# Eight modulation sums over partitions made by GpSimd instead of TensorE, in a one-core decoder layer

## The chip, the cores and the metric

The kernel runs on one core of a Trainium2 chip. A core has TensorE (PE, matmuls into PSUM; PEld is its weight load), VectorE (DVE), ScalarE (ACT), GpSimd (POOL) and SyncE (SP, which issues most transfers here), and sixteen DMA engines that serve all queues. The metric is the device time of one execution in microseconds; beside it stands the profile of one execution.

## The reference

One layer of a decoder trunk for 256 tokens of width 2048, in float32. A conditioning vector `c` gives six modulation rows, shift, scale and gate for each of two sub-layers:

```python
mod = silu(c) @ w_ada[l] + b_ada[l]                    # (2048) @ (2048 x 12288)
sh1, sc1, gt1, sh2, sc2, gt2 = split(mod, 6)
h = rmsnorm(x, g_pre_mix) * (1 + sc1) + sh1
y = token_mixer(h, ...)       # gated linear attention and block attention, merged, then @ w_o
x = x + gt1 * rmsnorm(y, g_post_mix)
h = rmsnorm(x, g_pre_ffn) * (1 + sc2) + sh2
y = conv_ffn(h, ...)          # up projection, width-3 convolution, gelu gate, down projection
x = x + gt2 * rmsnorm(y, g_post_ffn)
```

## The kernel before

**Matmuls.** Each weight tile of 128x2048 is loaded by SP into one of four slots of `raw`. ACT rounds it into `hi` (line 450), DVE makes the remainder `lo = raw - hi` (`split_lo`, line 751, in the up projection line 1193), and PE multiplies `hi` with the activations' two parts and `lo` with their first part. ACT and DVE work three tiles ahead of PE; a slot is loaded again when PE's `used` says so. All of this follows one fixed order of tiles, which each engine has as its own program: 33 gate-stage tiles, 4 heads of 12 (each `I`, step `n`), 16 merge tiles, 16 tiles of the output projection `w_o` (`kt`), 22 passes of 4 tiles of the up projection, 44 tiles of the down projection.

**Modulation.** The product with `w_ada` is not made by matmuls. DVE multiplies a slab of it by a column of `silu(c)` and accumulates over 16 units, so that each partition holds a part of the sum; what remains is a sum over the 128 partitions. The first shift and scale are made in the gate stage (`head_unit`, line 761, `first_sums`). The other four rows come in eight parts of 1024 columns. POOL loads one unit of 128x1024 after the other into the two slots of `ada` (line 436), always waiting until the unit two before is used, and DVE accumulates it into `acc_a` or `acc_b` (`ada_unit`, lines 775 and 780; `row_unit`, line 1162, in the up projection). Parts 0 to 3 are the second shift and scale, parts 4 and 5 the first gate, 6 and 7 the second gate. DVE's units stand at fixed places of its program, one or two behind each split (`UNITS_3`, `UNITS_H`, `UNITS_L`, `UNITS_M`), and DVE, which works in order, waits there for the load.

**The eight sums.** PE makes them. For parts 0 to 3, behind tile `n == 5` of head `I`, eight matmuls with a column of ones give eight columns in PSUM bank 6 (line 1434); DVE copies them into `mods` (line 1009). For parts 4 to 7 `row_sums` (line 1487) multiplies by a matrix of ones, two matmuls of 512 columns, so that every partition gets the whole row; DVE's `gate_row` (line 1050) multiplies the row in PSUM into `G1` or `G2`. Parts 4 and 5 are summed behind tiles 0 and 2 of the output projection, parts 6 and 7 in passes 8 and 17 of the up projection. `zero_acc` clears an accumulator for the next part, and POOL loads the bias into its first partition (`bias_row`).

**Around it.** In a head, DVE makes the operands `Mb` of the Gram products from `qk` and `eb` (lines 917 and 918), the first two at step 2; PE takes the first behind tile `n == 3`. In the merge stage DVE makes remainders of the branch outputs (`branch_lo`, line 953, into `og_om`), which PE's merge tiles wait for. The last merge, transposed by PE (`merged_T(3)`), stands between tiles 1 and 2 of the output projection; its remainders (`merged_lo(3)`, line 1030) are waited for behind tile 2. In the up projection DVE ends each half pass with the convolution (lines 1179 and 1185) and, in the second, the product into `aT` (line 1190), and PE waits for that (`conv_done`) before it uses the same PSUM banks one pass later.

Of the kernel before, what the change touches and what calls it, by code (L numbers as in the profile page):

```python
# [12 lines left out]
P = 128  # L13
# [3 lines left out]
def layer_kernel(nc, x, c, w_ada, b_ada, g_pre_mix, w_in, w_alpha_up, b_alpha, g_gla_head, w_gla_out,  # L17
# [80 lines left out]
    out_v = out[0].rearrange("(t p) d -> p t d", p=P)  # L98

    ctx = ExitStack()  # L100
    with ctx:
# [91 lines left out]
        def sems(names):  # L193
# [10 lines left out]
        unit_done, ada_used, acc_zero, mod_done, mods_ready, part_read = sems(  # L204
            "unit_done ada_used acc_zero mod_done mods_ready part_read")
# [19 lines left out]
        g_done, g_ready = sems("g_done g_ready")  # L225
# [146 lines left out]
        def _(pool):  # L372
# [41 lines left out]

            pool.wait_ge(mod_done, 4)
            for u in range(8 * KT):
                part, t = divmod(u, KT)
                if u == 4 * KT - 2:
                    bias_row(4, acc_a)
# [16 lines left out]
                pool.dma_start(ada[:, u % 2, :], wada[:, t, PART_COL[part]:PART_COL[part] + 1024]).then_inc(ada_in[u % 2], 16)  # L436

# [298 lines left out]
        def _(dve):  # L736
# [29 lines left out]
            def ada_unit():  # L766
# [5 lines left out]
                if t == 0 and part < 4:  # L772
                    if part >= 2:
                        dve.wait_ge(mod_done, 4 + part - 1)
# [8 lines left out]
            def zero_acc(part):  # L783
                dve.memset((acc_b if part == 5 else acc_a)[:, :], 0.0).then_inc(acc_zero, 1)
# [170 lines left out]
            for I in range(HEADS):  # L955
                for n in range(HEAD_N):
# [50 lines left out]
                    if n == 6:  # L1007
                        dve.wait_ge(mod_done, 4 + I + 1)
                        dve.tensor_copy(modsf[:, M_SH2 * KT + 8 * I:M_SH2 * KT + 8 * I + 8], ps[:, 6, 0:8]).then_inc(part_read, 1)
# [40 lines left out]
            def gate_row(k, G, bank, sem_in):  # L1050
# [3 lines left out]
                dve.tensor_tensor(G[:, cs], ps[:, bank:bank + 2, :].rearrange("p b n -> p (b n)"), G[:, cs], ALU.mult).then_inc(g_ready, 1)  # L1054
# [110 lines left out]
            def up_pass(i, last=False, row=None, sums=None, tasks=(1, 3)):  # L1165

                for n in range(4):
# [28 lines left out]
                    if sums is not None and n == 2:  # L1196
                        gate_row(sums - 4, G2, 4 if sums == 6 else 6, g2_in)
# [10 lines left out]
            with dve.Fori(18, UP_ITERS - 1) as i:  # L1208
# [27 lines left out]
        def _(pe):  # L1236
# [163 lines left out]
            for I in range(HEADS):  # L1400
                for n in range(HEAD_N):
# [26 lines left out]
                    if n == 5:  # L1428
# [185 lines left out]
```

## Time and profile before

| | us |
|---|---|
| median of 3 runs | 1492.04 (1488.78 to 1494.1) |
| the profiled execution | 1490.43 |
| its span | 1488.4 |
| PE busy in it | 1442.5 |
| DVE busy | 1106.7 |
| ACT busy | 701.6 |
| POOL busy | 89.4 |

The span reaches from the first to the last instruction. Busy time of PE is modelled: matmuls are pipelined, and a busy PE need not be at its peak. A timeline row gives the start and the time in us, the engine, the line, the operation, what it writes and reads, how many instructions were joined to one row, and in brackets how long the engine had been idle before and which instruction ended that. DMA issues are not counted as busy.

### The profile page before, as it was taken

The numbers are of one execution on the slowest core, as the hardware profiler recorded it, in microseconds if no ns is written. First come the engines' busy times: TensorE is split into PE (matmuls) and PEld (weight loads), VectorE is DVE, ScalarE is ACT, GpSimd is POOL, SyncE is SP. The second block draws the span as 40 slices with busy tenths as digits, with TensorE's granted clock in tenths as the row PEclk, the third lists the DMA queues.
The fourth block names the chain that finished last, engine by engine and source line by source line (L and its number), as shares of the span: only waits on it lengthen the run. The fifth ranks groups of instructions, "written<-read, shape, count | busy, mean of one in ns | idle before, by whom it ended". The sixth has DMA issues, their size and how long they took to land.

```text
span 1488.4 us, 19888 instructions
## 1 busy us (share of the span) xinstructions
PE 1442.5 (97%) x7418; PEld 1233.7 (83%) x7418; DVE 1106.7 (74%) x1125; ACT 701.6 (47%) x707; POOL 89.4 (6%) x177
## 2 busy tenths in 40 slices
PE   2999999999999999999899999999999999999998
PEld 2788788888888888878788888888888888888886
DVE  5999878889898987865588777777777666555445
ACT  4444343353545456424564544554544555334443
POOL 4000001110101010100000000000000000000000
PEclk9999999999999999999999999999999999999999
DMA  9999879897979877876466777676775655555553
GB/s 362 387 378 367 272 233 324 258 310 255 305 260 306 273 250 250 300 253 233 154 214 234 234 237 229 208 239 221 246 239 170 198 181 192 192 197 197 188 193 127
DMA packets 235815, 367.05 MB, mean 247 GB/s; under 512 B 11487, under 2 KB 161505, under 8 KB 234994
## 3 DMA queue, kind: packets, MB, share of 16 engines
q1 hardware_dynamic: 215824, 294.69, 59.6%
q0 software_dynamic: 18848, 69.23, 13.4%
q10 hardware_dynamic: 1090, 2.40, 0.4%
q8 instruction: 36, 0.59, 0.2%
q14 instruction: 17, 0.14, 0.0%
HBM read 364.18 MB, written 2.10 MB: 246 GB/s over the span
## 4 chain that ended last, share of the span: by engine, by line
PE 81%; DVE 8%; DMA 6%; issue 3%; ACT 2%; SPq 0%; DVEq 0%
PE ps L1238 81%; DMA ada<-in_w_ada 3%; DVE acc L761 2%; DVE acc_a L780 1%; DVE lo L751 1%; DMA adar<-in_w_ada 1%; DMA raw<-in_w_in 1%; DVE GA L871 1%; ACT hi L450 1%; DMA raw<-in_w_o 0%; DVE x L1086 0%; DMA raw<-in_w_down 0%; ACT junk L618 0%; DVE acc_b L780 0%; PE ps L1457 0%
## 5 line engine op out<-in xcount | busy, mean ns | idle before, releaser
L1238 PE MATMUL ps<-hT,hi 128*128 128x512 f32 x1936 | 465.7, 393 | 0.0
L1238 PEld LDWEIGHTS ps<-hT,hi 128*128 128x128 f32 x1936 | 356.3, 188 | 71.0 <-issue 1.0
L450 ACT ACTIVATE hi<-raw 128x2048 fp32r<-128x2048 f32 x116 | 222.1, 1916 | 288.3 <-DMA raw<-in_w_in 193.3
L751 DVE TENSOR_TENSOR lo<-raw,hi 128x2048 fp32r<-128x2048 f32 x117 | 267.2, 2286 | 63.6 <-ACT hi L450 63.4
L1238 PEld LDWEIGHTS ps<-hT,lo 128*128 128x128 f32 x1936 | 248.2, 191 | 9.4
L1238 PE MATMUL ps<-hT,lo 128*128 128x256 f32 x1936 | 251.1, 283 | 0.0
L1193 DVE TENSOR_TENSOR lo<-raw,hi 128x2048 fp32r<-128x2048 f32 x88 | 199.1, 2290 | 32.2 <-ACT hi L709 32.0
L1238 PE MATMUL ps<-hi,hT 128*128 128x512 f32 x768 | 188.8, 399 | 2.5 <-DVE hT L830 2.5
L1238 PE MATMUL ps<-hi,asp 128*128 128x512 f32 x704 | 175.8, 389 | 0.0
L1238 PEld LDWEIGHTS ps<-hi,hT 128*128 128x128 f32 x768 | 145.9, 192 | 33.2 <-issue 2.6
L709 ACT ACTIVATE hi<-raw 128x2048 fp32r<-128x2048 f32 x88 | 166.0, 1906 | 11.5 <-DMA raw<-in_w_up 10.1
L1238 PEld LDWEIGHTS ps<-hi,asp 128*128 128x128 f32 x704 | 132.1, 188 | 27.4
L1217 DVE TENSOR_TENSOR lo<-raw,hi 128x2048 fp32r<-128x2048 f32 x40 | 91.7, 2292 | 49.5 <-ACT hi L722 49.5
L436 POOL DMA_DIRECT2D ada<-in_w_ada x128 | 67.8, 529 | 885.3 <-DVE acc_a L1162 295.6
L1238 PE MATMUL ps<-lo,asp 128*128 128x512 f32 x352 | 96.2, 389 | 0.1
L1238 PE MATMUL ps<-lo,hT 128*128 128x512 f32 x384 | 94.8, 389 | 0.0
L687 ACT ACTIVATE cv<-ps 128x512 f32<-128x512 f32 x44 | 26.4, 600 | 138.0 <-PE ps L1238 138.0
L761 DVE SCALAR_TENSOR_TENSOR acc<-adar,scol,acc 128x1024 f32<-128x1024 f32 x60 | 77.0, 1283 | 11.0 <-DMA adar<-in_w_ada 7.2
L1238 PEld LDWEIGHTS ps<-lo,hT 128*128 128x128 f32 x384 | 72.1, 188 | 15.0
L1238 PEld LDWEIGHTS ps<-lo,asp 128*128 128x128 f32 x352 | 66.0, 188 | 14.3 <-DVE lo L751 0.6
L698 ACT ACTIVATE asp<-aT 128x256 fp32r (+1 forms) x44 | 18.0, 416 | 124.7 <-PE ps L1238 124.7
L722 ACT ACTIVATE hi<-raw 128x2048 fp32r<-128x2048 f32 x40 | 76.0, 1901 | 0.0
(202 smaller groups left out, 1269.5 us busy)
## 6 DMA issues: line engine op xcount, KB each, us to landing
raw<-in_w_up SPq DMA_DIRECT2D x176, 512.0 KB, 4.4
raw<-in_w_in SPq DMA_DIRECT2D x162, 512.0 KB, 5.7
ada<-in_w_ada POOLq DMA_DIRECT2D x128, 512.0 KB, 4.9
raw<-in_w_down SPq DMA_DIRECT2D x88, 512.0 KB, 4.3
adar<-in_w_ada SPq DMA_DIRECT2D x64, 512.0 KB, 9.4
raw<-in_w_o SPq DMA_DIRECT2D x32, 512.0 KB, 4.8
raw<-in_w_gla_out SPq DMA_DIRECT2D x16, 512.0 KB, 4.9
raw<-in_w_moba_out SPq DMA_DIRECT2D x16, 512.0 KB, 5.1
```

What stands on the lines that cost most here:

```text
L436: pool.dma_start(ada[:, u % 2, :], wada[:, t, PART_COL[part]:PART_COL[part] + 1024]).then_inc(ada_in[u % 2], 16)
L450: act.activation(hi[:, w % 4, :], raw[:, w % 4, :], ACT.Copy).then_inc(hi_done, 1)
L687: act.activation(cv[:, :, :], ps[:, 2 * g:2 * g + 2, TOK:], ACT.Copy).then_inc(cross5, 1)
L698: act.activation(asp[:, k, 0:TOK], aT[:, ds(kt, 1), :], ACT.Copy).then_inc(a_hi, 1)
L709: act.activation(hi[:, w % 4, :], raw[:, w % 4, :], ACT.Copy).then_inc(hi_done, 1)
L722: act.activation(hi[:, (w + 3) % 4, :], raw[:, (w + 3) % 4, :], ACT.Copy).then_inc(hi_done, 1)
L751: dve.tensor_tensor(lo[:, w % 4, :], raw[:, w % 4, :], hi[:, w % 4, :].bitcast(F32), ALU.subtract).then_inc(lo_done, 1)
L761: ins = dve.scalar_tensor_tensor(a, adar[:, u % 8, :], scol[:, t:t + 1], a, ALU.mult, ALU.add)
L780: ins = dve.scalar_tensor_tensor(acc[:, :], ada[:, u % 2, :], scol[:, t:t + 1], acc[:, :], ALU.mult, ALU.add)
L1193: dve.tensor_tensor(lo[:, k, :], raw[:, k, :], hi[:, k, :].bitcast(F32), ALU.subtract).then_inc(lo_done, 1)
L1217: dve.tensor_tensor(lo[:, k, :], raw[:, k, :], hi[:, k, :].bitcast(F32), ALU.subtract).then_inc(lo_done, 1)
L1238: return pe.matmul(out_, lhsT, rhs, start=start, stop=stop)
```

## The change

All eight sums are made by GpSimd's `partition_all_reduce`, in place in `acc_a` or `acc_b`, after which every partition holds the whole row. POOL issues the sum of a part behind the load of unit 1 of the next part. For parts 0 to 3 POOL then writes one partition's row to a DRAM tensor and, one load later, waits for that write and reads it back as eight columns of `mods`. PE's column and row sums go, with the waits for them; DVE's copies of columns go. `gate_row` reads the accumulator in SBUF and moves to tiles 3 and 6 of the output projection and to passes 9 and 19 of the up projection; part 7 starts one pass later. DVE waits for the columns (`part_in`) before it overwrites an accumulator, and before it makes the second scale, which moves from tile 4 to tile 8. On PE four row tiles (not three) precede `merged_T(3)`'s use, and the transposes move from behind tile 1 to behind tile 2.

```diff
+    part_rows = nc.dram_tensor("part_rows", [4, 1024], F32, kind="Internal").ap()
 # POOL
+            def sum_rows(part, acc):
+                pool.wait_ge(ada_used, KT * part + KT)
+                pool.partition_all_reduce(acc[:, :], acc[:, :], P, bass.bass_isa.ReduceOp.add).then_inc(row_sum, 1)
+                if part < 4:
+                    pool.wait_ge(row_sum, part + 1)
+                    pool.dma_start(part_rows[part:part + 1, :], acc[0:1, :]).then_inc(row_out, 16)
+
+            def row_columns(part):
+                pool.wait_ge(row_out, 16 * (part + 1))
+                pool.dma_start(modsf[:, M_SH2 * KT + 8 * part:M_SH2 * KT + 8 * part + 8],
+                               part_rows[part].rearrange("(k p) -> p k", p=P), allow_slow_non_contiguous=True).then_inc(part_in, 16)
             for u in range(8 * KT):
                 part, t = divmod(u, KT)
+                if t == 2 and part:
+                    sum_rows(part - 1, acc_b if part in (2, 4, 6) else acc_a)
+                if t == 3 and 0 < part < 5:
+                    row_columns(part - 1)
...
+            sum_rows(7, acc_a)
 # DVE
                 if t == 0 and part < 4:
                     if part >= 2:
-                        dve.wait_ge(mod_done, 4 + part - 1)
+                        dve.wait_ge(part_in, 16 * (part - 1))
...
             def zero_acc(part):
+                if part < 6:
+                    dve.wait_ge(part_in, 16 * (part - 1))
+                else:
+                    dve.wait_ge(g_ready, part - 5 if part == 6 else 3)
...
-                    if n == 6:
-                        dve.wait_ge(mod_done, 4 + I + 1)
-                        dve.tensor_copy(modsf[...], ps[:, 6, 0:8]).then_inc(part_read, 1)
...
-                dve.wait_ge(g_done, k + 1)
+                dve.wait_ge(row_sum, 4 + k + 1)
-                dve.tensor_tensor(G[:, cs], ps[:, bank:bank + 2, :]..., G[:, cs], ALU.mult).then_inc(g_ready, 1)
+                dve.tensor_tensor(G[:, cs], acc[:, :], G[:, cs], ALU.mult).then_inc(g_ready, 1)
             for kt in range(KT - 3):
-                if kt == 0:
-                    gate_row(0, G1, 4, g1_in)
                 split_lo(W_WO + kt + 3)
                 if kt == 0:
                     merged_lo(3)
-                    gate_row(1, G1, 4, g1_in)
-                if kt == 2:
+                if kt == 3:
+                    gate_row(0, G1, acc_a, g1_in)
+                if kt == 4:
                     zero_acc(6)
-                if kt == 4:
+                if kt == 6:
+                    gate_row(1, G1, acc_b, g1_in)
+                if kt == 8:
+                    dve.wait_ge(part_in, 64)
...
-            up_pass(8, sums=6)
-            with dve.Fori(9, 17) as i:
-                up_pass(i, row=(7, 9))
-            up_pass(17, sums=7)
+            up_pass(8)
+            up_pass(9, sums=6)
+            with dve.Fori(10, 18) as i:
+                up_pass(i, row=(7, 10))
+            up_pass(18)
+            up_pass(19, sums=7)
 # PE
-                    if n == 5:
-                        pe.wait_ge(ada_used, KT * I + KT)
-                        for j in range(8):
-                            ins = mm(ps[:, 6, j:j + 1], acc[:, P * j:P * (j + 1)], ones[:, 0:1])
...
-            def row_sums(acc, bank):
-                for b in range(2):
-                    ins = mm(ps[:, bank + b, :], ones[:, :], acc[:, 512 * b:512 * (b + 1)])
...
-                if kt < 3:
+                if kt < 4:
                     one_row_tile(k, mT[:, kt, :], kt == 0, False, 0, W_WO + kt + 1)
-                if kt == 0:
-                    row_sums(acc_a, 4)
-                if kt == 1:
-                    merged_T(3)
                 if kt == 2:
-                    row_sums(acc_b, 4)
-                    pe.wait_ge(mt_ready, 4)
-                    one_row_tile(W_WO % 4, mT[:, 0, :], True, False, 1, W_WO + 1, (2, 3))
-                    one_row_tile(W_WO % 4, mT[:, 0, :], True, False, 1, W_WO + 1, (0, 1)).then_inc(used, 1)
-                    for j in (1, 2):
+                    merged_T(3)
+                    one_row_tile(W_WO % 4, mT[:, 0, :], True, False, 1, W_WO + 1, (0, 1))
+                if kt == 3:
+                    pe.wait_ge(mt_ready, 4)
+                    one_row_tile(W_WO % 4, mT[:, 0, :], True, False, 1, W_WO + 1, (2, 3)).then_inc(used, 1)
+                    for j in (1, 2, 3):
                         one_row_tile((W_WO + j) % 4, mT[:, j, :], False, False, 1, W_WO + j + 1).then_inc(used, 1)
```

## Rows read from the trace of the kernel before

**Rows 1.** the page's busy time of each engine, share of the span, instructions

```profile
PE 1442.5 (97%) x7418; PEld 1233.7 (83%) x7418; DVE 1106.7 (74%) x1125; ACT 701.6 (47%) x707; POOL 89.4 (6%) x177
```

**Rows 2.** head stage stretch: us, busy of PE, PEld, DVE, ACT, POOL; clock, DMA

```profile
330.00:480.00 150.00, 149.36 (x837) 130.81 (x836) 131.75 (x180) 68.35 (x81) 18.45 (x36) 1.00 0.87 280
```

**Rows 3.** PE's sums by shape (busy us, mean ns), then timeline rows

```profile
L1238 PE MATMUL ps<-ones,acc_a 128*128 128x1 f32 x32 | 3.7, 245 | 0.0
L1238 PE MATMUL ps<-acc_a,ones 128*128 128x512 f32 x12 | 5.7, 598 | 0.8 <-DVE GA L1022 0.8
...
351.26 1.84 PE L1238 MATMUL ps<-ones,acc_b 128*128 128x1 f32 x16
352.97 3.92 PE L1238 MATMUL ps<-hi,hT 128*128 128x512 f32 x16
...
644.90 1.96 PE L1238 MATMUL ps<-acc_a,ones 128*128 128x512 f32 x4 [0.81 <-DVE GA L1022]
```

**Rows 4.** DVE's residual step (ns min/median/max), and the timeline of GpSimd's copy

```profile
L1086 DVE SCALAR_TENSOR_TENSOR x<-yt,stat,x x2: 745/1560/2376, 737.6 to 738.2; 128x512 f32<-128x512 f32 x2
...
737.59 2.46 POOL L429 CAST hi<-raw 128x2048 fp32r<-128x2048 f32 x1 [59.65 <-DMA raw<-in_w_up]
```

**Rows 5.** second head, timeline: GpSimd's load, two DVE steps, PE's Gram product

```profile
330.87 0.53 POOL L436 DMA_DIRECT2D ada<-in_w_ada  x1 [0.86 <-DVE acc_b L780]
...
332.81 0.63 DVE L941 SCALAR_TENSOR_TENSOR tg<-tg,grt 128x512 f32<-128x512 f32 x1
...
338.15 0.28 DVE L918 TENSOR_TENSOR Mb<-qk,eb 128x128 f32<-128x128 f32 x1
...
338.98 0.39 PE L1238 MATMUL ps<-Mb 128*128 128x128 f32 x2
```

**Rows 6.** third head, timeline: DVE's accumulations and their waits, PE's Gram product

```profile
405.27 0.75 DVE L775 TENSOR_SCALAR acc_b<-ada,scol 128x1024 f32<-128x1024 f32 x1 [0.63 <-DMA ada<-in_w_ada]
...
407.95 1.28 DVE L780 SCALAR_TENSOR_TENSOR acc_b<-ada,scol,acc_b 128x1024 f32<-128x1024 f32 x1 [1.93 <-DMA ada<-in_w_ada]
...
417.69 0.49 PE L1238 MATMUL ps<-Mb 128*128 128x128 f32 x2 [0.64 <-DVE Mb L918]
```

**Rows 7.** timeline of DVE at the entry of the fourth head

```profile
477.18 1.28 DVE L780 SCALAR_TENSOR_TENSOR acc_a<-ada,scol,acc_a 128x1024 f32<-128x1024 f32 x1 [0.52 <-DMA ada<-in_w_ada]
479.33 1.29 DVE L780 SCALAR_TENSOR_TENSOR acc_a<-ada,scol,acc_a 128x1024 f32<-128x1024 f32 x1 [0.87 <-DMA ada<-in_w_ada]
```

**Rows 8.** first head, timeline: DVE's split, PE's remainders of that tile

```profile
266.81 2.28 DVE L751 TENSOR_TENSOR lo<-raw,hi 128x2048 fp32r<-128x2048 f32 x1
...
278.85 1.98 PE L1238 MATMUL ps<-lo,hT 128*128 128x512 f32 x8
```

**Rows 9.** merge stage, timeline: DVE's step and remainder, PE's tile

```profile
560.79 0.63 DVE L941 SCALAR_TENSOR_TENSOR tg<-tg,grt 128x512 f32<-128x512 f32 x1
...
564.06 1.23 DVE L953 TENSOR_TENSOR og_om<-oo,og_om 128x1024 fp32r<-128x1024 f32 x1 [1.13 <-ACT og_om L536]
...
567.63 3.92 PE L1238 MATMUL ps<-hi,og_om 128*128 128x512 f32 x16
```

**Rows 10.** output projection, timeline: DVE's last unit, two row tiles of PE

```profile
649.26 1.28 DVE L780 SCALAR_TENSOR_TENSOR acc_b<-ada,scol,acc_b 128x1024 f32<-128x1024 f32 x1
...
660.65 1.98 PE L1238 MATMUL ps<-hi,mT 128*128 128x512 f32 x8
...
663.38 1.98 PE L1238 MATMUL ps<-hi,mT 128*128 128x512 f32 x8
```

**Rows 11.** up projection, timeline: DVE's convolution and product, PE's row sum

```profile
928.60 0.98 DVE L1179 SCALAR_TENSOR_TENSOR cv<-up,cols,cv 128x256 f32<-128x256 f32 x2 [0.93 <-ACT cv L691]
...
931.41 0.69 DVE L1190 TENSOR_TENSOR aT<-cv,ub 128x512 f32 x1 [0.81 <-ACT cv L695]
...
937.20 1.88 PE L1238 MATMUL ps<-acc_a,ones 128*128 128x512 f32 x4
```

**Rows 12.** the page's DMA queue: packets, MB, share of 16 engines

```profile
q1 hardware_dynamic: 215824, 294.69, 59.6%
```

More of the change, by code:

```diff
@@ L202, in layer_kernel @@
         pool_step, dve_step, act_step, conv_step = sems("pool_step dve_step act_step conv_step")
[L204 to L205 removed]
+        unit_done, ada_used, acc_zero, mod_done, mods_ready = sems(
+            "unit_done ada_used acc_zero mod_done mods_ready")
         scol_ready, xsq, xsqrt, xn_ready, colsT, cols_read = sems("scol_ready xsq xsqrt xn_ready colsT cols_read")
@@ L1196, in up_pass @@
                     if sums is not None and n == 2:
-                        gate_row(sums - 4, G2, 4 if sums == 6 else 6, g2_in)
+                        gate_row(sums - 4, G2, acc_a, g2_in)
                         if sums == 6:
@@ L1203, in _ @@
                 up_pass(i, row=(6, 0))
-            up_pass(8, sums=6)
-            with dve.Fori(9, 17) as i:
-                up_pass(i, row=(7, 9))
-            up_pass(17, sums=7)
-            with dve.Fori(18, UP_ITERS - 1) as i:
+            up_pass(8)
[4 more added lines that the diff above has]
+            up_pass(19, sums=7)
+            with dve.Fori(20, UP_ITERS - 1) as i:
                 up_pass(i)
@@ L1427, in _ @@
                         gram(I, n - 3)
-                    if n == 5:
+                    if n == 9:
+                        pe.wait_ge(evac, 5 * I + 4)
                         if I:
                             pe.wait_ge(om_f, I)
-                        pe.wait_ge(ada_used, KT * I + KT)
-                        acc = acc_b if I % 2 else acc_a
-                        for j in range(8):
-                            ins = mm(ps[:, 6, j:j + 1], acc[:, P * j:P * (j + 1)], ones[:, 0:1])
-                        ins.then_inc(mod_done, 1)
-                    if n == 9:
-                        pe.wait_ge(evac, 5 * I + 4)
-                        pe.wait_ge(part_read, I + 1)
                         for hd in range(2):
@@ L1545, in h2_is_ready, with up_pass @@
                     pe.wait_ge(h2_ready, {0: 3, 4: 4, 8: 7, 12: 8}[k])
-            def up_pass(i, sums=None, order=range(4)):
+            def up_pass(i, order=range(4)):
                 for p_, n in enumerate(order):
@@ L1554, in up_pass @@
                                   None if order == range(4) else h2_is_ready).then_inc(used, 1)
-                    if sums is not None and n == 1:
-                        pe.wait_ge(ada_used, KT * sums + KT)
-                        row_sums(acc_a, 4 if sums == 6 else 6)
             up_pass(0, order=UP_FIRST)
-            with pe.Fori(1, 8) as i:
-                up_pass(i)
-            up_pass(8, 6)
-            with pe.Fori(9, 17) as i:
-                up_pass(i)
-            up_pass(17, 7)
-            with pe.Fori(18, UP_ITERS) as i:
+            with pe.Fori(1, UP_ITERS) as i:
                 up_pass(i)
```

17 lines of the change are left out of this document (4 added, 13 removed).

## The prediction, made before the changed kernel ran

> **What bounds the kernel now.** I read the page's busy shares first. TensorE (PE) is busy for 97% of the span, VectorE (DVE) for 74%, GpSimd (POOL) for 6% [rows 1]. An average says nothing of a stage, so the stages come next. From 330 to 480 us, inside the head stage, PE is busy 149.36 of 150 us, DVE 131.75 of 150, and the DMA engines 0.87 of the time [rows 2]. PE sets the pace there, and DVE has hardly 12% to spare. So I looked for where DVE arrives only just in time: at the first Gram product of a head. In the second head DVE's `Mb` is ready at 338.15 + 0.28 = 338.43 and PE takes it at 338.98 [rows 5]. In the third PE waits 0.64 us for it, at 417.69 [rows 6]. Between DVE's entry of a head and PE's fourth tile of it, a delay of DVE is a delay of PE of nearly the same size. This is what the change is weighed against.
>
> **What is removed, and its worth.** PE loses eight sums, all on the path of the busy engine. The column sums are 3.7 us busy for the two out of `acc_a` and as much for the two out of `acc_b`; three row sums are 5.7 us, so all four 7.6 [rows 3]. Together 15.0 us. Matmuls overlap: a column sum starts at 351.26 and is 1.84 us busy, but the tile behind it starts at 352.97, after 1.71 [rows 3]. So 15.0 x 1.71 / 1.84 = 13.9 us. One row sum of the output projection also waits 0.81 us for a product of the last merge [rows 3], and in the new order PE has three row tiles to do before it needs that product. Gain: 13.9 + 0.8 = 14.7 us. DVE's four copies of 128x8 out of PSUM go too, which I count at nothing. The gate rows are read from SBUF in place of PSUM and stand behind later tiles; the gates are first used behind the whole output projection (or the whole second half), which covers that. Without the cover each would cost about what DVE's accumulation on the same 128x1024 does, 1.28 us [rows 10].
>
> **What is added on GpSimd: eight sums over the partitions of 128x1024.** No row shows that instruction. GpSimd's one large copy runs 2.46 us for 2048 elements [rows 4], so 1.23 us for a pass over 1024. That is the lower end, since the sum must read its input once. The upper end is one pass for each partition, 128 x 1.23 = 157 us. Between them, halving 128 partitions takes seven steps, and with one pass to write back that is 8 x 1.23 = 9.8 us; the geometric mean of the ends is 13.9 us. I take T = 12 us, between these two, and carry both ends.
>
> **Where the price falls: the read port.** GpSimd is nearly idle, so its own time would cost nothing. But while its copy ran from 737.59 to 740.05, DVE's `x` step on 512 columns, which reads two SBUF operands and started at 738.2, lasted 2.376 us; the same step just before it, at 737.6, lasted 0.745 [rows 4]. It ended 0.55 us behind the copy. The one that comes second stands still. DVE's split of the weights, its accumulations and its level operands all read two SBUF operands, so I let each sum stop such work for T. The row shows this for a copy, which reads all the time; that a sum holds the port from first to last is my assumption. The Trainium skill (SBUF — State Buffer, "Who interferes with whom") says that whoever issues first keeps the shared pair for the whole instruction; by it all of T counts, and by a sum that holds the port only for two passes of 1.23 us next to nothing is lost and the change gains some 14 us.
>
> **The sums one by one.** Each starts when the load issued on POOL behind the sixteenth accumulation of its part is through: 330.87 + 0.53 = 331.4 for part 1 [rows 5]; I read the other seven starts in the same way. PE's stall is T, less what passes before the first blocked step of DVE, less idle of DVE that can be used up, less PE's lead.
> - Part 0: start 266.0. The split at 266.81 is blocked; its weights are ready at 269.1 and wanted at 278.85 [rows 8]. T - 10.6 = 1.4 us.
> - Part 1: the step at 332.81 is blocked, and `Mb` is 0.5 us early [rows 5]. T - 1.9 = 10.1 us.
> - Part 2: start 402.2, DVE blocked 0.2 us later; its waits of 0.63 and 1.93 us for loads can be used up before 417.69 [rows 6]. T - 2.7 = 9.3 us.
> - Part 3: a split has the port first; the sum begins at its end, 0.5 us ahead of the blocked unit at 477.18. DVE's next wait, 0.87 us, can be used up [rows 7]. T - 1.4 = 10.6 us.
> - Part 4: start 558.5, blocked at 560.79; `og_om` is ready at 565.3 and PE takes it at 567.63 [rows 9]. T - 4.6 = 7.4 us.
> - Part 5: the last unit ends at 650.5 [rows 10]. The split behind it wins the port until 652.7, then the sum runs, then the split of the fifth row tile. Meanwhile PE has half of two tiles and the four row tiles of 660.65 to 663.38 = 2.73 us each [rows 10] to do, to about 665.6, less 2.3 for the split. T - 10.6 = 1.4 us. Here the new order is the cover.
> - Parts 6 and 7: start 926.8, blocked at 928.60; `aT` is ready at 932.1 and the tile that needs its bank can start at 937.20, once the sum there is gone [rows 11]. T - 6.9 = 5.1 us each.
> Together 50.4 us. For T over 10.6 us this is 8T - 45.6; it equals the 14.7 us gained at T = 6.3 us, where parts 1 to 4 give 4T - 10.6.
>
> **Other added work.** The four columns come back as 1024 single elements each. Queue 1 takes 59.6% of sixteen engines' span for 215824 packets [rows 12], so 66 ns a packet, and 1024 x 66 / 16 = 4.2 us on all engines, four times. Weights are loaded three tiles ahead and `ada` two units ahead; I take 0 and keep 0 to 17 us. POOL's wait for the row's write stands ahead of the load of unit 16p + 3, which has to wait for one more accumulation anyhow: 0. DVE's new waits for the columns come a whole part later (or eight tiles, for the zeroing), and its gate rows two passes of the up projection behind sums 6 and 7. At 12 us none of them is late; what queues behind them on DVE is the splits, so PE.
>
> **Sum.** 50.4 - 14.7 = +35.7 us on the profiled execution's 1490.43 us (its span is 1488.4, 2.0 lie around it): 1526.1. The median of the runs is 1.6 us above that execution, so 1528 us.
>
> **Rivals.**
> 1. *The sum is short, or doesn't hold the port: faster.* PE loses 14.7 us of work and DVE is hardly stopped. With T up to 3 us, or a port held for two passes, parts 1 to 3 cost 0 to 3 us: 1477 to 1480 us. Whether this side wins is decided at T = 6.3 us. For it: one pass costs 1.23 us, and POOL has nothing else to do. Against it: a sum over partitions has to carry values between lanes, which no pass of a copy does.
> 2. *Balance.* T from 5.2 to 7.3 us, within 0.3% of before: 1488 to 1496 us.
> 3. *Partition after partition.* T = 157 us: 8T - 45.6 is 1210 us, so about 2690 us. For it: no row excludes it. Against it: seven eighths of the engine would stand idle. The Trainium skill (GPSIMD Engine Reference, "Cross-partition — where GPSIMD wins") gives 247.7 us for a reduction of 128x2048 along the partitions; half of that, an estimate, is 124 us here and would make some 2420 us. That is another instruction, and no run here shows it.
>
> **How the numbers follow.** The forecast, T from 7.3 to 20 us with the port held, has 0.53; its own range is 1496 to 1592 us (8 x 20 - 45.6 - 14.7 = +100). Rival 1 has 0.32, rival 2 0.10, rival 3 0.05. A range for 8 in 10 has to take in rival 1's usual time, so it runs from 1476 to 1592. A measurement of this kernel can tell about 0.3%, 4.5 us, from no change: faster 0.32, within 0.10, slower 0.58.
>
> **What the profile after would show.** GpSimd has eight equal instructions more; their length is T. If the port is held, a DVE split or accumulation that starts beside one lasts until its end, and PE stalls some 10 us for DVE in each of the heads 2 to 4, and hardly at parts 0 and 5. If DVE's steps beside a sum keep their length, the lock is wrong, and the kernel comes out near 1478. If DVE waits longer for `ada` behind the column loads, the zero for the single elements is wrong. A stall in the output projection would say that the new order does not cover part 5.

## The result, and the profile after

The changed kernel takes 1502.35 us (median of 7 runs, 1496.7 to 1505.64), the kernel before 1491.99 beside it (7 runs, 1488.46 to 1494.1): 1.0067 times as long, 95% interval 1.0046 to 1.0089. That is +10.4 us where +35.7 had been forecast. The profiled execution is the longest of the seven, 1505.64 us with a span of 1503.9; between the two profiled executions the span grows by 15.5 us, and the rows below explain that number, 5 us of which the medians don't have.

The busy line of the page after, which answers to [rows 1]:

```profile
PE 1435.0 (95%) x7338; PEld 1228.1 (82%) x7338; DVE 1129.0 (75%) x1121; ACT 700.8 (47%) x707; POOL 151.3 (10%) x193
```

TensorE (PE) has 80 matmuls fewer, but its busy time falls by only 7.5 us, where 15.0 us of work were taken out. VectorE (DVE) is busy 22 us longer although it lost four copies. To see where, I cut both spans at the same five events: the `qk` matmul ahead of the first head's Gram products, the last product of `A` with `vmv`, the first row tile of the output projection, the first matmul with `diag`, the first matmul with `asp`. The columns are: stretch and its length, busy time (and instructions) of PE, PEld, DVE, ACT and POOL, then granted clock, DMA share and GB/s. Heads, merge, output projection and second half up to the down projection, of the kernel before:

```profile
258.90:546.74 287.84, 285.71 (x1592) 249.93 (x1591) 253.79 (x352) 134.05 (x160) 35.32 (x67) 1.00 0.86 281
546.74:641.20 94.46, 94.28 (x436) 78.42 (x435) 76.22 (x54) 50.95 (x40) 8.43 (x16) 1.00 0.77 264
641.20:735.52 94.32, 92.34 (x402) 74.02 (x400) 50.81 (x40) 36.59 (x36) 1.55 (x3) 1.00 0.56 195
735.52:1241.25 505.73, 502.64 (x2888) 443.50 (x2889) 384.18 (x400) 265.93 (x278) 19.39 (x33) 1.00 0.68 221
```

The same four stretches of the changed kernel:

```profile
260.14:562.90 302.76, 285.67 (x1527) 247.93 (x1527) 270.73 (x348) 133.95 (x161) 66.13 (x80) 0.97 0.83 267
562.90:660.12 97.22, 94.70 (x437) 78.42 (x435) 78.87 (x54) 50.67 (x40) 14.45 (x17) 1.00 0.76 260
660.12:755.51 95.39, 90.17 (x394) 73.56 (x392) 51.54 (x40) 36.68 (x36) 8.94 (x5) 0.98 0.54 192
755.51:1257.39 501.88, 497.64 (x2880) 440.35 (x2881) 388.10 (x400) 265.17 (x278) 31.46 (x35) 1.00 0.68 223
```

The heads grow by 14.9 us, the merge by 2.8, the output projection by 1.1 (its removed work should have made it shorter), the second half shrinks by 3.9; the start and the down projection make +0.6. In the heads PE waits 302.76 - 285.67 = 17.1 us instead of 287.84 - 285.71 = 2.1. And it is busy for the same 285.7 us with 65 matmuls fewer: the 7.4 us that were taken out came back as slower matmuls, at a granted clock of 0.97 in place of 1.00.

GpSimd's sums, by line (count, busy us, mean ns, idle before them):

```profile
L419 POOL PARTITION_ALL_REDUCE acc_a<-acc_a x5 | 30.7, 6138 | 28.9 <-DVE acc_a L1184 21.8 <-issue 7.1
L419 POOL PARTITION_ALL_REDUCE acc_b<-acc_b x3 | 19.4, 6483 | 0.1
```

So T is 6.06 us in most of the sums (two of them take 6.40 and 7.32), where 12 had been taken. What the sums do to DVE, timeline of the heads (start, length):

```profile
338.71 6.07 POOL L419 PARTITION_ALL_REDUCE acc_b<-acc_b  x1
...
338.44 1.74 DVE L963 RECIPROCAL rs<-rs 128x256 f32<-128x256 f32 x1
340.10 3.65 DVE L964 SCALAR_TENSOR_TENSOR tg<-tg,grt 128x512 f32<-128x512 f32 x1
...
412.91 6.06 POOL L419 PARTITION_ALL_REDUCE acc_a<-acc_a  x1
...
412.50 4.97 DVE L876 COPY eb<-bc 128x128 f32<-128x128 f32 x1
...
485.67 6.96 DVE L770 TENSOR_TENSOR lo<-raw,hi 128x2048 fp32r<-128x2048 f32 x1
```

The `tg` step of 0.63 us [rows 5] takes 3.65, a copy of 128x128 takes 4.97, a split of 2.28 [rows 8] takes 6.96. The first two end 1.0 and 1.5 us ahead of the sum's recorded end. The split holds 6.96 - 2.28 = 4.7 us that aren't its own, the copy about as much, and the `tg` step 3.65 - 0.63 = 3.0. So a sum stops DVE for up to 4.7 us. Not every step is stopped: DVE's reciprocal at 338.44, just ahead of the `tg` step, takes the 1.74 us that it takes elsewhere, though 1.5 us of it lie beside the sum. PE's matmuls at the entries of the four heads, in brackets the wait:

```profile
264.15 0.80 PE L1262 MATMUL ps<-Mb 128*128 128x128 f32 x2 [3.29 <-DVE Mb L941]
264.60 6.11 PE L1262 MATMUL ps<-hT,hi 128*128 128x512 f32 x16
...
348.80 0.80 PE L1262 MATMUL ps<-Mb 128*128 128x128 f32 x2 [5.78 <-DVE Mb L941]
349.25 6.44 PE L1262 MATMUL ps<-hT,hi 128*128 128x512 f32 x16
...
430.58 0.49 PE L1262 MATMUL ps<-Mb 128*128 128x128 f32 x2 [2.68 <-DVE Mb L941]
430.82 3.90 PE L1262 MATMUL ps<-hT,hi 128*128 128x512 f32 x16
...
512.25 0.79 PE L1262 MATMUL ps<-Mb 128*128 128x128 f32 x2 [5.33 <-DVE Mb L941]
512.70 5.03 PE L1262 MATMUL ps<-hT,hi 128*128 128x512 f32 x16
```

Sixteen matmuls that take 3.90 us behind the wait of 2.68 take 6.44 behind the wait of 5.78. The granted clock there is not full any more (stretch 348 to 354 us, columns as above):

```profile
348.00:354.00 6.00, 5.20 (x13) 4.23 (x14) 6.00 (x15) 2.87 (x4) 2.01 (x3) 0.50 0.31 91
```

0.50 of 2.4 GHz is the lower of the two levels, 1.2 GHz. TensorE had stood still since 343.0; the clock fell near the end of that wait and was full again by 356 us.

The first of the four entries lies ahead of any sum. PE waits there 1.8 us longer than before (1.49), and the tiles behind the wait take 2.4 us more, at a clock of 0.50 from 264 to 268 us. Six other runs below with the same program up to that place wait 1.21 to 2.49 us there. So some 4 of the 15.5 us are this execution's own and not the change's.

### The profile page after: what moved, and what is told of

The parts are those of the page before. It is cut to its first block, busy times and chain, and to the rows that moved or that the text cites. A ratio compares the mean times of both kernels' runs of the same rounds, so it can differ in the third digit from the quotient of the medians.

```text
span 1503.9 us, 19676 instructions
## 1 busy us (share of the span) xinstructions
PE 1435.0 (95%) x7338; PEld 1228.1 (82%) x7338; DVE 1129.0 (75%) x1121; ACT 700.8 (47%) x707; POOL 151.3 (10%) x193
## 4 chain that ended last, share of the span: by engine, by line
PE 68%; DVE 12%; DMA 11%; issue 5%; ACT 3%; POOL 1%; SPq 0%; DVEq 0%
PE ps L1262 68%; DMA ada<-in_w_ada 6%; DVE acc L780 2%; DVE lo L770 2%; DMA raw<-in_w_in 1%; DVE acc_a L799 1%; DVE acc_b L799 1%; DMA raw<-in_w_o 1%; ACT hi L469 1%; DMA adar<-in_w_ada 1%; DMA raw<-in_w_gla_out 1%; DVE GA L894 1%; DVE rs L963 0%; POOL acc_a L419 0%; DVE x L1108 0%
## 5 line engine op out<-in xcount | busy, mean ns | idle before, releaser
L1262 PE MATMUL ps<-hT,hi 128*128 128x512 f32 x1936 | 470.8, 396 | 1.7 <-DVE hT L1130 1.1
L1262 PEld LDWEIGHTS ps<-hT,hi 128*128 128x128 f32 x1936 | 360.6, 191 | 73.3 <-issue 1.3
L1262 PEld LDWEIGHTS ps<-lo,hT 128*128 128x128 f32 x384 | 72.1, 188 | 14.9
L1201 DVE SCALAR_TENSOR_TENSOR cv<-up,cols,cv 128x256 f32<-128x256 f32 x88 | 46.9, 535 | 39.1 <-ACT cv L710 38.8
```

Source lines behind the costliest of these rows:

```text
L1201: dve.scalar_tensor_tensor(cv[:, ct, :], up[:, ct, 1:TOK + 1], cols[:, ds(f + COL_CONV + 2 * FT, 1)], cv[:, ct, :], ALU.mult, ALU.add).the ...
L1262: return pe.matmul(out_, lhsT, rhs, start=start, stop=stop)
```

## The experiments

All ratios are to the kernel before, with the 95% interval; the changed kernel's own is 1.0046 to 1.0089. Four theories stood against each other: the sums stop DVE, and with it PE; the loads behind the sums in GpSimd's queue come late; a wait of PE costs twice, by itself and by the slow clock behind it; the new order of the output projection holds the slots of `raw` too long.

**Sums left out, GpSimd still occupied.**

```diff
...
-                pool.partition_all_reduce(acc[:, :], acc[:, :], P, bass.bass_isa.ReduceOp.add).then_inc(row_sum, 1)
+                if part < 4:
+                    for j in range(24):
+                        made(pool.memset(idle_[:, :], 0.0))
+                    pool.memset(idle_[:, :], 0.0).then_inc(row_sum, 1)
+                else:
+                    pool.partition_all_reduce(acc[:, :], acc[:, :], P, bass.bass_isa.ReduceOp.add).then_inc(row_sum, 1)
```

> The changed kernel with the sums of parts 0 to 3 left out, and 25 small memsets on GpSimd, together about 6 us, in the place of each; so the shift and scale columns hold one partition's terms and not their sum. GpSimd's queue, its row write, its column read and the loads behind them stay as late as they are. Theory (it is the sum's use of SBUF beside VectorE that costs): VectorE's steps keep their lengths, the waits for Mb go, 1484 to 1490 us. Rival (late loads): 1499 to 1503 us.

Measured: 1495.92 us, ratio 1.0017 (0.9996 to 1.0038), 6.4 us less than the changed kernel but above the 1484 to 1490 expected. The heads' row:

```profile
256.92:542.54 285.62, 280.37 (x1529) 243.92 (x1528) 252.75 (x348) 133.56 (x160) 59.75 (x175) 0.99 0.87 283
```

The profiled execution took 1487.27 us, 8.7 under the median, so its 17.1 us less in the heads (302.76 to 285.62) are too many: by the medians 6.4 of the 10.4 us are gone. DVE's busy time in the heads is that of before again (252.75; before 253.79). So the sums' stop of DVE goes, and with it most of the loss. One thing more goes with it: GpSimd's idle time of some 7 us ahead of its first sum, shown further below, which lies in the first head in the changed kernel and in the merge here (7.06 us, at 561). And one wait for `Mb`, of 3.62 us in the fourth head, stays, behind a wait of DVE for a load:

```profile
481.88 1.28 DVE L805 SCALAR_TENSOR_TENSOR acc_a<-ada,scol,acc_a 128x1024 f32<-128x1024 f32 x1 [3.55 <-DMA ada<-in_w_ada]
```

Late loads are a cost of their own, in one head of four here. Merge and output projection, which keep their sums, are 1.4 and 2.7 us longer than before (95.88 and 97.00 us).

**Sums of the heads given back to TensorE.**

```diff
-                if t == 2 and part:
+                if t == 2 and part >= 5:
                     sum_rows(part - 1, acc_b if part in (2, 4, 6) else acc_a)
-                if t == 3 and 0 < part < 5:
-                    row_columns(part - 1)
...
 # TensorE
+                    if n == 5:
...
+                        pe.wait_ge(ada_used, KT * I + KT)
+                        acc = acc_b if I % 2 else acc_a
+                        for j in range(8):
+                            ins = mm(ps[:, 6, j:j + 1], acc[:, P * j:P * (j + 1)], ones[:, 0:1])
+                        ins.then_inc(mod_done, 1)
```

> The changed kernel with the sums of parts 0 to 3 and their columns given back to TensorE as they were before; parts 4 to 7 stay on GpSimd. Theory (the four sums in the heads cost 22 us and bring 7.4): the heads take the 287.8 us that they took before instead of 302.8, and the time is 1485 to 1490 us. Rival (GpSimd's sums cost everywhere alike, or the loss is in the start and the merge): 1494 us or more.

Measured: 1490.09 us, 0.9988 (0.9960 to 1.0015). The heads take 288.28 us, as before the change:

```profile
258.48:546.76 288.28, 285.65 (x1593) 249.99 (x1592) 253.73 (x352) 134.05 (x160) 35.40 (x67) 1.00 0.85 281
```

The four sums in the heads, with their row writes and column reads, are the whole loss: without them the time is not to be told from before. The other four bring about nothing together (merge 5.0 us longer in this profile, output projection 0.4 and second half 2.4 shorter).

**Only the two sums of the up projection on GpSimd**, all else as before:

```diff
+                if u == 7 * KT + 2:
+                    sum_rows(6)
...
+            sum_rows(7)
```

> The kernel before with parts 6 and 7 alone summed by GpSimd, in the up projection; all else as before. Theory (this stage alone turns the removed work into time, 3.8 us, and the instruction's presence costs 1.4 us at the start): 1488 to 1491 us. Rival (the sum's presence costs nothing at the start): 1487 to 1488 us. If the output projection's two sums are worth something on GpSimd, the run with the heads given back is faster than this one; by my account of that stage it is 1 to 4 us slower.

Measured: 1488.77 us, 0.9983 (0.9967 to 1.0000), and measured once more:

> The kernel with parts 6 and 7 alone on GpSimd once more, in more rounds, since its gain of 3.4 us lay at the edge of its interval. Theory (3.8 us of TensorE's work leave a stage in which VectorE has time to be stopped): 1487 to 1490 us, a ratio of 0.997 to 0.9985 with the whole interval below 1. Rival (the gain was the spread of the runs): 1491 us or more.

Measured: 1489.82 us, 0.9987 (0.9969 to 1.0005). The stage gets 2.6 us shorter (503.15 us from 736.54 to 1239.69, before 505.73), but neither interval lies below 1: a gain of 2 to 3 us that these measurements do not tell from none. Moving parts 4 and 5 as well adds nothing to it (1490.09 above).

**The old order of the output projection.**

```diff
-                if kt < 4:
+                if kt < 3:
                     one_row_tile(k, mT[:, kt, :], kt == 0, False, 0, W_WO + kt + 1)
+                if kt == 1:
+                    merged_T(3)
                 if kt == 2:
-                    merged_T(3)
...
```

> The changed kernel with the output projection's order put back: three row tiles ahead of the last merge, the merge behind the second. Theory (four row tiles hold all four slots of raw weights until the fourth has been used twice, so the next loads start late): the waits of 1.59 us for the low parts at 669 us and of 2.57 us for the high parts at 692.89 us vanish, and with them the slow tile behind the second; 1497 to 1499 us, 3 to 5 us less than the changed kernel's 1502.35. Rival (those waits come from a VectorE that enters the stage late): they stay, 1501 to 1503 us.

Measured: 1508.68 us, 1.0093 (1.0058 to 1.0128); the theory of the slots falls as an account of the loss. The stage is 95.00 us long, with the new order 95.39. The two waits of the new order did shrink or go (0.21 us for a low part is left), and another came, for DVE's last merge:

```profile
674.42 1.42 PE L1262 MATMUL ps<-hi,mT 128*128 128x512 f32 x4 [3.00 <-DVE mT L1050]
```

In the changed kernel the waits in that stage are these:

```profile
669.13 1.19 PE L1262 MATMUL ps<-lo,mT 128*128 128x512 f32 x4 [1.59 <-DVE lo L770]
...
692.89 3.54 PE L1262 MATMUL ps<-hi,mT 128*128 128x512 f32 x8 [2.57 <-ACT hi L469]
```

Where the sums on PE stood, PE has to wait for something in either order. That the whole kernel came out 6 us above the changed one, with the heads alike (303.06 us), I can't put down to the order: the two intervals overlap, and in its profile the merge, which the edit leaves alone, is 2.6 us longer (with a wait of 2.43 us at 643.11), and the clock of the whole execution is 0.983 (0.987 in the changed kernel).

**TensorE's old work of the heads and the output projection back, as work for nobody.**

```diff
+                    if n == 5:
...
+                        for j in range(8):
+                            mm(ps[:, 6, j:j + 1], ones[:, :], ones[:, 0:1])
...
+                if kt in (0, 2):
+                    for b in range(2):
+                        mm(ps[:, 4 + b, :], ones[:, :], cols[:, 0:512])
```

> The changed kernel, with as many matmuls on TensorE as it did for the sums before, at the same places of the heads and of the output projection; their results are used by nobody. So TensorE has 12.0 us of its old work back, and GpSimd still makes the sums. Theory (the sums turned TensorE into the one that waits, so the work they saved is only waited away): within 3 us of the changed kernel, 1499 to 1505 us. Rival (TensorE is still the bound and the sums cost elsewhere): 1512 to 1516 us.

Measured: 1512.51 us, 1.0142 (1.0099 to 1.0184), 10.2 us above the changed kernel and in the rival's range. By the profiles my theory fell for the heads and held for the output projection. Heads and output projection:

```profile
259.70:568.33 308.63, 293.86 (x1592) 255.88 (x1591) 269.22 (x347) 133.88 (x160) 66.73 (x79) 0.97 0.80 262
...
664.09:759.62 95.53, 92.44 (x401) 74.04 (x399) 49.82 (x39) 36.69 (x36) 7.62 (x4) 1.00 0.53 191
```

In the output projection two sums of some 1.9 us each [rows 3] lengthen the stage by 0.1 (the profiles with the new order spread from 93.4 to 97.0). The wait of 1.59 us is gone, that of 2.57 is 1.86, and the tile behind it takes 2.14 us in place of 3.54: the added work filled waits. In the heads 7.4 us added cost 5.9. The two profiled executions are only 5.8 us apart where the medians are 10.2, so both figures are of these executions. A count that fits the heads, DVE's waits for PE:

```profile
DVE Mb L940 <- PE ps L1262: 11.8, 9, 2.3
```

(us in total, times, longest). In the changed kernel DVE waits 3.4 us for PE at that line, in the kernel before 10.0. Inside a head the two engines wait for each other in turn, at each level of `Mb`; so what is added to either one there is likely paid for. That is my reading, and no run tests it by itself.

**VectorE given more work, GpSimd untouched** (the kernel before):

```diff
+                    if I and n == 0:
+                        for j in range(7):
+                            dve.reduce_max(idle_[:, 8 * I + j:8 * I + j + 1], causal[:, :], AX.X)
```

> The kernel before, GpSimd not changed, with seven more maxima over 128x512 on VectorE (0.69 us each, 4.6 us in a row, their result used by nobody) at the start of heads 2 to 4, about where the sums fall in the changed kernel. Theory (VectorE has no slack in the heads, and any 4.6 us taken from it come back as waits of TensorE, and some of them as a slow clock behind the wait): 12 to 20 us more, 1504 to 1512 us. By the cover that the prediction gave those places (1.9, 2.7 and 1.4 us): 7.8 us more, 1500 us. Rival (it is GpSimd's late loads that cost, not VectorE's stop): under 3 us more, below 1495 us.

Measured: 1503.67 us, 1.0074 (1.0052 to 1.0096), +11.5 us, just under the range expected. No sum of GpSimd, no load later than before (DVE waits less for `ada` in the heads than before), and the same loss as that of the changed kernel. The heads, and the entry of the second:

```profile
258.09:557.75 299.66, 290.73 (x1592) 253.38 (x1591) 266.30 (x373) 133.63 (x160) 35.33 (x67) 0.98 0.82 270
```

```profile
343.09 0.79 PE L1242 MATMUL ps<-Mb 128*128 128x128 f32 x2 [2.83 <-DVE Mb L919]
343.54 5.05 PE L1242 MATMUL ps<-hT,hi 128*128 128x512 f32 x16
```

PE waits 299.66 - 290.73 = 8.9 us, 6.8 more than before, and is busy 5.0 us longer with the same matmuls. Of the 6.8, 6.5 lie at the entries of heads 2 to 4 (2.83, 1.40 and 2.25 us more than before), where the cover figures of the prediction give 2.7, 1.9 and 3.2 for 4.6 us. The 5.0 are the clock, which no term of the prediction has; some 1.7 of them follow the wait of 1.81 us at the entry of the first head, ahead of the first maximum.

**Sums issued later in the head.**

```diff
+            SUM_AT = {2: 7, 3: 9, 4: 11}
...
-                if t == 2 and part:
+                if part and t == SUM_AT.get(part, 2):
...
```

> The changed kernel with the sums of parts 1 to 3 issued five, seven and nine loads later, so that they lie in the middle of a head. Theory (a sum stops VectorE for some 4.5 us where VectorE reaches TensorE's next operand only just in time): the waits for Mb of 5.78, 2.68 and 5.33 us at the heads' starts and the slow tiles behind two of them go, and 1486 to 1491 us are left. Rival (the sum and its DMAs sit in GpSimd's queue ahead of the loads, and late loads hold VectorE): the delay is only moved, 1499 to 1503 us.

Measured: 1511.75 us, 1.0128 (1.0068 to 1.0188): no better place. The sum now stops an `Mb` step itself (0.28 us [rows 5], here 4.93), but PE takes the next level right behind it without a wait:

```profile
448.02 6.06 POOL L419 PARTITION_ALL_REDUCE acc_a<-acc_a  x1
...
447.72 4.93 DVE L941 TENSOR_TENSOR Mb<-qk,eb 128x128 f32<-128x128 f32 x1 [0.55 <-PE ps L1263]
...
452.88 0.60 PE L1263 MATMUL ps<-Mb 128*128 128x128 f32 x4
```

PE's waits stand elsewhere: 7.02 and 4.50 us at the entries of heads 3 and 4, some 60 us behind the start of a sum, and there DVE had waited for loads. At head 3:

```profile
407.76 1.28 DVE L800 SCALAR_TENSOR_TENSOR acc_a<-ada,scol,acc_a 128x1024 f32<-128x1024 f32 x1 [3.59 <-DMA ada<-in_w_ada]
...
417.66 1.28 DVE L800 SCALAR_TENSOR_TENSOR acc_b<-ada,scol,acc_b 128x1024 f32<-128x1024 f32 x1 [4.67 <-DMA ada<-in_w_ada]
...
427.39 0.80 PE L1263 MATMUL ps<-Mb 128*128 128x128 f32 x2 [7.02 <-DVE Mb L942]
```

These two waits of DVE are 8.3 us where it waited 2.6 before [rows 6]. So the delay was only moved, as the rival had it, but not because the loads sat behind the sum: behind it GpSimd waits 2.39 us for DVE before it issues the next load (at 371.50). GpSimd loads a unit when DVE has used the one two before, so a DVE that was stopped gets its loads late, and no single gap takes the stop up: in the kernel before DVE's longest idle time in a head is 2.14 us, at 534.26. That the stop reaches the next entry in this way is argued from these rows; no run breaks the chain. A third wait, 5.23 us, stands in the first head, whose sum was not moved.

**Twice the all-reduce.**

```diff
                 if part < 4:
                     pool.wait_ge(row_sum, part + 1)
+                    pool.partition_all_reduce(acc[:, :], acc[:, :], P, bass.bass_isa.ReduceOp.max).then_inc(row_max, 1)
+                    pool.wait_ge(row_max, part + 1)
...
```

> The changed kernel with a second all-reduce (a maximum over rows that are equal by then) behind each of the sums of parts 0 to 3, so some 12 us of it in each head. Theory (VectorE is stopped for most of each sum, at a place without slack): 4.5 to 6 us more in three heads, 1515 to 1524 us. By the prediction's own formula the four parts cost 6 us each once they are past their cover, 24 us in all: 1526 us. Rival (a head pays once for whatever happens at its start, the cold clock behind it): 1502 to 1507 us.

Measured: 1518.78 us, 1.0195 (1.0159 to 1.0231), 16.4 us more than the changed kernel. The second reduction is shorter than the first, and it stops DVE for 3.98 - 2.28 = 1.7 us:

```profile
344.08 3.47 POOL L422 PARTITION_ALL_REDUCE acc_b<-acc_b  x1
...
344.38 3.98 DVE L772 TENSOR_TENSOR lo<-raw,hi 128x2048 fp32r<-128x2048 f32 x1
```

Four more stops of 1.7 us are 6.8; the heads grow by 10.7 (313.46 us), of which PE's waits are 6.4 and its slower matmuls 4.3 (clock 0.95). The rival, that a head pays once, falls. The second reduction also holds GpSimd's queue longer, so this run doesn't part the stop from late loads.

**Sums in four pieces of 256 columns.**

```diff
+                if 2 <= t < 6 and 0 < part < 5:
+                    sum_piece(part - 1, acc_b if part in (2, 4) else acc_a, t - 2)
...
+                a = acc[:, 256 * j:256 * (j + 1)]
+                ins = pool.partition_all_reduce(a, a, P, bass.bass_isa.ReduceOp.add)
```

> The changed kernel with each of the sums of parts 0 to 3 cut in four pieces of 256 columns, one ahead of each of four loads instead of all ahead of one; the column read follows three loads later. Theory (VectorE's stop goes with the columns, and it is the long stop that makes TensorE wait long enough to lose its clock): VectorE's stops are 1.1 to 1.3 us each, no wait of TensorE in the heads is above 3 us, the granted clock stays up there, 1490 to 1497 us. Rival (each sum has a fixed price, near that of the whole): VectorE is stopped for 10 us or more in each head, above 1510 us.

Measured: 1493.68 us, 1.0015 (0.9989 to 1.0042), 8.7 us less than the changed kernel. A piece, a step that it stops (0.28 us else), and the heads:

```profile
420.22 1.74 POOL L427 PARTITION_ALL_REDUCE acc_a<-acc_a  x1
...
419.87 1.54 DVE L954 TENSOR_TENSOR Mb<-qk,eb 128x128 f32<-128x128 f32 x1
```

```profile
259.58:549.29 289.71, 282.21 (x1529) 245.10 (x1528) 267.28 (x348) 134.57 (x160) 69.67 (x91) 0.99 0.86 278
```

A piece takes 1.74 us and stops this step for 1.26. Not every piece stops DVE: those at 332.99 and 412.44 fall beside a reciprocal, which keeps its 1.74 us. By DVE's busy time in the heads, against the run without sums, four pieces take (267.28 - 252.75) / 4 = 3.6 us from it, a whole sum (270.73 - 252.75) / 4 = 4.5. The heads are 13.1 us shorter. Some 3.5 us of that are the smaller stop, and 1.9 lie at the first head's entry, ahead of any piece. The rest is in line with stops so short that they mostly fit between two things that PE needs; no run shows that by itself. PE's waits come to 289.71 - 282.21 = 7.5 us (one, of 3.1 us, above the 3 expected).

**TensorE kept busy while it waits.**

```diff
+                        for j in range(6 if I else 0):
+                            mm(ps[:, 4, TOK:], ones[:, :], cols[:, 0:TOK])
```

> The changed kernel with six more matmuls of 256 columns on TensorE, whose results are used by nobody, in each of heads 2 to 4, right ahead of its first wait for Mb, so that TensorE has 3 to 4 us to do while it would wait (the waits were 5.78, 2.68 and 5.33 us). Theory (a wait of that length costs twice, by itself and by the slow clock behind it): more work makes it faster, the slow tiles of 6.44 and 5.03 us come back to 3.9, 1496 to 1500 us. Rival (the clock falls whatever TensorE does in the wait, or the added work delays the wait's end): 1503 to 1512 us.

Measured: 1500.87 us, 1.0063 (1.0040 to 1.0086); by its interval not to be told from the changed kernel, and just above what was expected. The entries of heads 2 and 4:

```profile
341.67 2.76 PE L1262 MATMUL ps<-cols,ones 128*128 128x256 f32 x12
347.91 0.49 PE L1262 MATMUL ps<-Mb 128*128 128x128 f32 x2 [3.48 <-DVE Mb L941]
348.15 5.50 PE L1262 MATMUL ps<-hT,hi 128*128 128x512 f32 x16
...
505.62 2.75 PE L1262 MATMUL ps<-cols,ones 128*128 128x256 f32 x12
510.58 0.49 PE L1262 MATMUL ps<-Mb 128*128 128x128 f32 x2 [2.20 <-DVE Mb L941]
510.82 3.92 PE L1262 MATMUL ps<-hT,hi 128*128 128x512 f32 x16
```

In head 4, where a wait of 2.20 us is left, the tile behind it is back at 3.92 us; in head 2, where 3.48 are left, it isn't. So 8.3 us of added work cost nothing. The heads are 3.6 us shorter in this profile, but 1.6 of that lie at the first head's entry, where nothing was added. That is in line with a second price of a wait; neither the time nor one tile shows it, and behind a wait of 2.25 us in the kernel with more work for DVE the tile took 5.50.

## Why the prediction was wrong in its size, and right in its sign by luck

- **The length T: the step that failed.** Taken 12 us, measured 6.06 in most sums, with a stop of 3.0 to 4.7 us; so the 50.4 us of stalls were far too many. Of the stalls of some 10 us that were to stand in each of heads 2 to 4, 5.78, 2.68 and 5.33 came. The formula 8T - 45.6 no longer holds there; part by part, T = 6.06 gives 13.6 us of stalls and so -1 us in all, and the measured stop of 4.7 us in T's place gives 8.2 and so -6.5 us. The measured length lies at the balance, 6.3 us, a case that had been given 0.10. So with the right length the prediction's own terms say no change or a gain; that the kernel is slower all the same comes from terms that it had left out or put at 0, the clock and the loads. The sign was luck. The page's figure for a reduction along the partitions (the Trainium skill, GPSIMD Engine Reference, "Cross-partition — where GPSIMD wins") is for another instruction, as was said; this one is some twenty times as fast as the estimate from it.
- **The lock: right, but shorter than the sum's record.** DVE's steps beside a sum do stand still, and one with a single SBUF input, the copy at 412.50, does too. They go on 1.0 to 1.5 us ahead of the recorded end. That copy began 0.4 us ahead of the recorded start and, 0.22 us long elsewhere, should have been through by then; so the start is rough too. The Trainium skill (SBUF — State Buffer, "Who interferes with whom") has the pair held for the whole instruction; the records of GpSimd's sums are rough, so these rows don't contradict it, they only say to count the stop, not the record.
- **The cover of each place: right for the stop alone.** In the kernel with more work for DVE, 4.6 us at heads 2 to 4 gave 6.5 us of waits where the figures 1.9, 2.7 and 1.4 give 7.8. In the changed kernel the wait in head 3 is 2.68 us, 4.7 - 2.7 = 2.0 and the 0.64 of before [rows 6]. Head 2's stop is 3.0 us, so 3.0 - 1.9 = 1.1 of its 5.78 are accounted for, and head 4 waits 2.0 us more than 4.7 - 1.4 = 3.3. In both DVE had waited for loads on its way to `Mb`. In head 2, the changed kernel first, then the kernel before:

```profile
329.15 1.28 DVE L799 SCALAR_TENSOR_TENSOR acc_b<-ada,scol,acc_b 128x1024 f32<-128x1024 f32 x1 [1.94 <-DMA ada<-in_w_ada]
336.57 1.28 DVE L799 SCALAR_TENSOR_TENSOR acc_b<-ada,scol,acc_b 128x1024 f32<-128x1024 f32 x1 [1.67 <-DMA ada<-in_w_ada]
...
327.89 2.67 DVE L780 SCALAR_TENSOR_TENSOR acc_b<-ada,scol,acc_b 128x1024 f32<-128x1024 f32 x2 [0.61 <-DMA ada<-in_w_ada]
```

  In head 4 it waited 0.57, 0.59 and 2.15 us (0.52 and 0.87 before [rows 7]). These longer waits, 3.0 and 1.9 us, are most of what the covers leave.
- **Loads, taken as 0 of 0 to 17 us: not 0.** In the fourth head of the kernel without the sums a wait for a load made 3.6 us alone, and with the sums moved later such waits came to 7.02 and 4.50. In the first head, where the prediction had hardly a stall, three runs (sums moved later, twice the all-reduce, dead work) have one of 5.23, 4.95 and 4.39 us, behind loads that came late; the changed kernel has none. What bears on it there: GpSimd stood idle for 7.09 us ahead of the first sum, released by nothing that the profile shows, with the loads queued behind it:

```profile
276.22 6.40 POOL L419 PARTITION_ALL_REDUCE acc_a<-acc_a  x1 [7.09 <-issue]
```

  The Trainium skill (GPSIMD Engine Reference, "Instruction dispatch") gives some 6 us for the first call of a routine that has to be loaded to GpSimd; the row's 7.09 us is near it, and the later sums of the heads start within 0.1 us of the load ahead of them.
- **The clock: left out.** PE's matmuls in the heads run 7.4 us longer than their number says, behind the waits of 5.78 and 5.33 us and one of 3.29 that lies ahead of any sum (264.15; 2.4 of the 7.4 us). Without this term the changed kernel's heads would cost half as much. It was in no row of before, whose clock there is 1.00 [rows 2] and whose longest wait in the heads is 1.49 us.
- **Gain of 14.7 us: a part of it was none.** 3.9 us came in the second half (2.1 to 3.9 in the other profiles of the same stage), what its two sums were worth; the stalls of 5.1 us each that stood against them did not come. In the output projection nothing came of the two sums (two of some 1.9 us and the 0.81 us wait [rows 3]): with them put back as dead work the stage was as long, its waits shorter. I had counted all matmuls of a busy engine as time; [rows 10] don't show what PE would wait for without them. In the heads the work taken out does count: without the sums, heads 2 and 3 have no wait left, and the heads are shorter than before by the 7.4 us less what the waits (3.1) and the slow clock (some 2) took back.
- **New order as the cover for part 5: right in what it names.** The row tiles run through 671 us with one wait of 1.59 us for a low part, and with the old order there is a wait of 3.00 us for `mT` in its place. The sign that the prediction had set, a stall in the output projection, came (1.59 and 2.57 us), but ahead of the sum and for weights, and both shrink or go with the old order.
- **Parts 4, 6 and 7.** At 6.06 us the formula gives 1.5 us for part 4 and nothing for 6 and 7. The merge lost 2.8, of which a wait of 1.26 us lies ahead of part 4's sum and only one of 0.26 right behind it; the up projection lost nothing.

In one sum: start +1.2; heads -7.4 of work, +15.0 of waits, +7.4 of slow clock; merge +2.8; output projection +1.1; second half -3.9; down projection -0.6. Together +15.6 us between the two profiles (15.5 by their spans). Of the 15.0 us of waits, 1.8 lie ahead of any sum; DVE's longer waits for loads at heads 2 and 4 are 4.9, and the remaining 8.3 are about what the stops give behind their covers. That split is an estimate from the rows. How much of the late loads the stops themselves cause stays open; the kernel without sums has 3.1 us more of waits in the heads than the kernel before (5.2 against 2.1).

## What to carry to other kernels

Where two engines feed each other step by step, price an operation on a third engine by the single stop that it makes on either, and not by its mean share, and look for the stop's price also at the next place where that engine comes only just in time: a stop of 4.7 us in the middle of a head was not paid there. A wait of TensorE of a few microseconds can be paid twice, as the wait and as the slow tile behind it, so it belongs in the sum as two terms, with a range for the second. Before work of the busy engine is counted as time saved, see what that engine would wait for without it.

## What the hardware showed that was not expected

- GpSimd's all-reduce over 128 partitions took 6.06 us for 1024 float32 columns and 1.74 us for 256, and it stopped VectorE for up to 4.7 and 1.26 us. A reciprocal of VectorE beside either kept its 1.74 us, while a copy of 128x128 stood still.
- A second all-reduce on the same data right behind the first, a maximum, took 3.2 to 4.6 us by its record and stopped VectorE for 1.7 us only. The runs don't show why.
- Not every wait cools TensorE, and its length alone doesn't decide here: behind waits of 2.20 and 2.68 us the next tile had its usual 3.9 us, behind waits of 1.81, 2.25 and 2.83 us in the kernel with more work for VectorE it took 5.39, 5.50 and 5.05. At one place of the output projection the tile behind a wait of 2.57 us took 3.54 us, and in the run without the heads' sums, behind 2.61 us, 2.12.
- The changed kernel's GpSimd program starts late: its first `affine_select` began at 12.68 us, in the kernel before at 1.67, behind 11.26 us of idle time that the profile gives to no releaser. PE's first matmul is 1.5 us later (18.00 against 16.52); at the heads +1.2 us are left, and -1.9 and +0.8 in the two runs that have only the up projection's sums, so nothing that stands out of the spread.
